# Four of eight expert pairs stored and fetched by index instead of three, and one weight piece sent in two transfers

## The diff under test

Four pairs are stored instead of three (`STORED = 4`), and the adding of fetched rows stays in the sixth and the eighth pair (`ADD_AT`). The first piece of the FFN that goes into a slot freed by an FFN piece (the second up half of pair 1, which takes the slot of pair 0's first gate half) is sent in two transfers of 1 MB. The first waits for a new semaphore, raised after two of the eight k steps of pair 0's gate products; the second waits, as the whole did, until that gate half is used.

```diff
--- before.py
+++ after.py
@@ -30,7 +30,7 @@
 CAP = 64
 NE = NG * EPG
 PAIRS = NE // 2
-STORED = 3
+STORED = 4
 NO_ROW = 8192
 EPS = 1e-6
 HUGE = 1e30
@@ -79,6 +79,21 @@
 
     n = PIECES * l + i
     return [m for m in range(n) if SLOT_OF[m // PIECES][m % PIECES] == SLOT_OF[l][i]]
+
+
+def split_piece(l):
+
+    return next(i for i in range(ATT_PIECES + 1, PIECES) if SLOT_OF[l][i] == SLOT_OF[l][ATT_PIECES])
+
+
+def transfers(l, i):
+
+    return [PIECES * m + split_piece(m) for m in range(DEPTH)].count(PIECES * l + i) + 1
+
+
+def landed(l, i):
+
+    return 16 * (sum(transfers(*divmod(m, PIECES)) for m in earlier(l, i)) + transfers(l, i))
 
 
 SM_GAIN = 0
@@ -179,7 +194,7 @@
     th_ready=PAIRS, act_ready=PAIRS, act_turned=PAIRS, actT_ready=PAIRS, pick_turned=PAIRS - STORED,
     pickT_ready=PAIRS - STORED, y_act=PAIRS, y_dve=PAIRS, scattered=4 * (PAIRS - STORED),
     added=4 * (PAIRS - STORED), weighted=1, dest_ready=1, y_stored=16 * STORED, yg_in0=32, yg_in1=32, yg_added=4,
-    nx_sq=2, nx_half=1, nx_ms=2, nx_rstd=2, nx_xn=2, nx_xn_dve=1, nx_turned=3, nx_hT_dve=3, nx_hT_act=4, ple_q=4, ple_kept=2, ple_z=2, ple_th=4,
+    nx_sq=2, nx_half=1, nx_ms=2, nx_rstd=2, nx_xn=2, nx_xn_dve=1, nx_turned=3, nx_hT_dve=3, nx_hT_act=4, ple_q=4, ple_kept=2, gate_half=1, ple_z=2, ple_th=4,
     ple_x=4)
 
 
@@ -347,7 +362,7 @@
             xg_ready th_ready act_ready act_turned actT_ready pick_turned pickT_ready y_act y_dve
             scattered added weighted dest_ready y_stored yg_in0 yg_in1 yg_added
             nx_sq nx_half nx_ms nx_rstd nx_xn nx_xn_dve nx_turned nx_hT_dve nx_hT_act
-            ple_q ple_kept ple_z ple_th ple_x padded fin_half fin_sum fin_rstd fin_x fin_dve fin_act""".split()
+            ple_q ple_kept gate_half ple_z ple_th ple_x padded fin_half fin_sum fin_rstd fin_x fin_dve fin_act""".split()
         s = {n: sem("l_" + n) for n in names}
         over = [{n: sem(f"l{l}_" + n) for n in "over_ld over_g over_t over_a over_y over_x over_l over_r over_h".split()}
                 for l in range(DEPTH)]
@@ -382,6 +397,13 @@
         def load_piece(sp, l, i):
             src = piece_src(l, i)
             before = earlier(l, i)
+            if transfers(l, i) == 2:
+                to, of = (v.rearrange("p (a k n) -> p a k n", a=2, n=512) for v in (home(l, i), src))
+                sp.wait_ge(s["gate_half"], cum(l, "gate_half", 1))
+                sp.dma_start(to[:, :, 0:2, :], of[:, :, 0:2, :]).then_inc(slot_in[SLOT_OF[l][i]], 16)
+                sp.wait_ge(piece_used, before[-1] + 1)
+                sp.dma_start(to[:, :, 2:4, :], of[:, :, 2:4, :]).then_inc(slot_in[SLOT_OF[l][i]], 16)
+                return
             if before:
                 sp.wait_ge(piece_used, before[-1] + 1)
             sp.dma_start(home(l, i)[:, 0:src.shape[1]], src).then_inc(slot_in[SLOT_OF[l][i]], 16)
@@ -476,7 +498,7 @@
                         m.then_inc(s["nx_turned"], 1)
 
             def arrived(i):
-                pe.wait_ge(slot_in[SLOT_OF[l][i]], 16 * (len(earlier(l, i)) + 1))
+                pe.wait_ge(slot_in[SLOT_OF[l][i]], landed(l, i))
 
             def turn(event, src):
 
@@ -832,6 +854,8 @@
                                    w2[:, a, kp, :], start=(k == 0), stop=(k == KT - 1))
                         if kp == KT // 2 - 1:
                             m.then_inc(piece_used, 1)
+                        elif j == 0 and b == 0 and k == 1:
+                            m.then_inc(s["gate_half"], 1)
 
                 if scatters:
                     pe.wait_ge(s["added"], cum(l, "added", 4 * (j - STORED - 1)))
@@ -1587,7 +1611,7 @@
                 if STORED <= j + 1 < PAIRS:
                     make_pickw(j + 1)
 
-            ADD_AT = (STORED + 2, STORED + 4)
+            ADD_AT = (STORED + 1, STORED + 3)
             for j in range(PAIRS):
                 activate(j)
             add_scattered(PAIRS - 1)
```

## What the kernel has to compute

```python
def hierarchical_moe(h, w_rg, b_rg, w_re, b_re, w_gate, w_up, w_down):
    ...
    tv, ti = lax.top_k(within, TOP_K_IN_GROUP)
    ew = jax.nn.softmax(tv, axis=-1) * gw
    ...
    for g in range(N_GROUPS):
        gate_g = jnp.where((gsel == g)[:, None], local, 0.0).astype(tok.dtype)
        sl = slice(g * EXPERTS_PER_GROUP, (g + 1) * EXPERTS_PER_GROUP)
        a = jax.nn.silu(jnp.einsum('td,edh->teh', tok, w_gate[sl])) * jnp.einsum('td,edh->teh', tok, w_up[sl])
        y = y + jnp.einsum('teh,ehd->td', a * gate_g[..., None], w_down[sl])
```

## The kernel as it stood

| what | value |
|---|---|
| median of 3 runs | 846.44 us (846.41 to 848.15) |
| the profiled execution's own time, its span | 848.07 us, 846.3 us |
| TensorE busy (PE) | 816.4 us, 96% of the span |
| VectorE, ScalarE, GpSimd busy | 32%, 18%, 2% |
| DMA queue of the weights (q1) | 254.72 MB, 72.8% of 16 engines' span |
| store and projection queue (q10) | 5.24 MB, 1.6% |
| indexed fetches (q0) | 1.46 MB, 0.5% |
| starts of pairs 0 to 7, first layer | 176.69, 201.82, 226.78, 251.75, 276.94, 305.55, 334.18, 362.81 us |
| start of the eighth pair, second layer | 776.05 us |
| last up half of the eighth pair, first layer | issued at 337.7 us, 33.9 us to landing |
| TensorE clock granted | 0.998 of full speed |

### Its profile

How to read it: one execution, slowest core, us unless ns; L and a number is a source line. 1 busy time by engine, 2 the same in 40 slices (tenths; PEclk the granted TensorE clock), 3 DMA queues, 4 the chain that set the end, 5 groups by cost and what they waited for, 6 DMA issues and landing times.

```text
span 846.3 us, 10194 instructions
## 1 busy us (share of the span) xinstructions
PE 816.4 (96%) x4164; PEld 440.2 (52%) x4164; DVE 270.0 (32%) x862; ACT 148.4 (18%) x402; POOL 18.5 (2%) x25
## 2 busy tenths in 40 slices
PE   5999999999999999999999999998999999999996
PEld 4888564444444434434488865544443344434342
DVE  2410592232121233233242118714211222413234
ACT  2010392200001000001211008702000010000111
POOL 0000000000001010000000000000000000100000
PEclk9999999999999999999999999999999999999999
DMA  9985315849999999999535832094999999999901
GB/s 379 385 316 194 133 54 198 329 189 425 426 431 425 427 425 425 430 427 422 210 145 199 351 137 101 1 379 168 372 424 430 428 422 431 424 426 427 415 9 50
DMA packets 21201, 262.10 MB, mean 310 GB/s; under 512 B 3005, under 2 KB 3005, under 8 KB 5536
## 3 DMA queue, kind: packets, MB, share of 16 engines
q1 hardware_dynamic: 18848, 254.72, 72.8%
q10 hardware_dynamic: 1152, 5.24, 1.6%
q0 software_dynamic: 1152, 1.46, 0.5%
HBM read 259.95 MB, written 4.19 MB: 312 GB/s over the span
## 4 chain that ended last, share of the span: by engine, by line
PE 92%; DVE 3%; issue 2%; ACT 2%; DMA 1%; POOL 0%; POOLq 0%; DVEq 0%; ACTq 0%
PE ps L831 26%; PE ps L870 13%; PE ps L505 12%; PE ps L785 7%; PE ps L698 7%; PE ps L512 5%; PE ps L924 5%; PE ps L794 4%; PE ps L651 2%; PE ps L764 2%; PE ps L527 1%; PE ps L677 1%; PE ps L568 1%; PE ps L636 1%; PE ps L805 1%
## 5 line engine op out<-in xcount | busy, mean ns | idle before, releaser
L831 PE MATMUL ps<-ring,work 128*64 128x512 f32 x736 | 160.7, 592 | 0.0
L831 PEld LDWEIGHTS ps<-ring,work 128*64 128x64 f32 x736 | 52.7, 137 | 104.1 <-issue 103.6
L505 PE MATMUL ps<-hT,ring 128*128 128x256 f32 x464 | 102.8, 384 | 1.2 <-DVE hT L1230 1.2
L505 PEld LDWEIGHTS ps<-hT,ring 128*128 128x128 f32 x464 | 88.9, 193 | 14.6 <-issue 2.4
L785 PEld LDWEIGHTS ps<-work,hT 128*128 128x128 f32 x512 | 59.0, 191 | 13.2 <-issue 13.2
L785 PE MATMUL ps<-work,hT 128*128 128x128 f32 x512 | 62.6, 278 | 1.7 <-DVE work L1477 1.7
L870 PE MATMUL ps<-ring,work 128*64 128x512 f32 x288 | 64.0, 596 | 0.0
L698 PE MATMUL ps<-ring,hT 128*128 128x512 f32 x128 | 57.2, 597 | 0.0
L924 PE MATMUL ps<-ring,hT 128*128 128x512 f32 x128 | 55.4, 592 | 0.0
L870 PE MATMUL ps<-work 128*64 128x512 f32 x224 | 49.8, 595 | 0.0
L1017 ACT ACTIVATE work<-work 128x128 f32<-128x128 f32 x96 | 42.8, 449 | 11.7 <-DVE work L1305 11.7
(11 more groups left out here) (208 smaller groups left out, 747.3 us busy)
## 6 DMA issues: line engine op xcount, KB each, us to landing
ring<-w_expert_up_dram SPq DMA_DIRECT2D x24, 2048.0 KB, 22.7
ring<-w_expert_gate_dram SPq DMA_DIRECT2D x22, 2048.0 KB, 19.7
ring<-w_expert_down_dram SPq DMA_DIRECT2D x18, 2048.0 KB, 28.5
work<-w_expert_down_dram SPq DMA_DIRECT2D x14, 2048.0 KB, 22.3
ring<-w_in_dram SPq DMA_DIRECT2D x10, 2048.0 KB, 11.8
costs<-w_expert_gate_dram SPq DMA_DIRECT2D x6, 2048.0 KB, 25.8
ring<-w_out_dram SPq DMA_DIRECT2D x4, 2048.0 KB, 8.7
work<-w_expert_gate_dram SPq DMA_DIRECT2D x4, 2048.0 KB, 19.4
```

Of the source, the lines that this page charges most:

```text
L505: m = mm(ps[:, bank, c:c + SEQ], w[:, k, col:col + P], hT[:, k, :], start=(k == 0), stop=(k == KT - 1))
L831: m = mm(ps[a * CAP:(a + 1) * CAP, b, :], xg[:, k, a * CAP:(a + 1) * CAP], w2[:, a, kp, :], start=(k == 0), stop=(k == KT - 1))
```

## A guess before measuring

The later of TensorE and the full transfers decides: of 3.6 us saved per layer only margins of about 0.5 and 1.1 us are kept, giving 844.8 us, between 842.9 and 846.8; 839.2 if nothing else bound.

## Timing with the edit

The kernel needs nearly the same time, 0.25% more.

The kernel takes 849.36 us (median of 11 runs, 847.22 to 850.66) against 846.47 us before (11 runs, 846.41 to 848.49). The ratio is 1.0025, 95% interval 1.0014 to 1.0036: slower, and outside the range that was forecast.

What follows compares the result with a forecast made beforehand.

Steps and rivals of the forecast that it cites:

- TensorE's work: Expert pairs of each layer: fifth pair drops from 28.61 to 25.19 us, fourth loses two transposes, 0.2 us; 3.6 us per layer.
- The fourth store and its fetch: Transfers, each layer: one more 512 KB store, 1.2 us at 427 GB/s, and about 0.25 MB more to fetch, 0.6 us.
- The margins of that half: Eighth pair's last up half: landing before use by 1.5 us (first layer), 0.9 (second); about 1.1 and 0.5 us kept.
- The full stretch can begin sooner by the eighth of the gate and up products, 1.7 us: Split piece, each layer: first half no longer waits for 13.73/8, 1.7 us; net, late pieces land 0.1 to 0.4 us later.
- waits in pairs 7 and 8 alone: TensorE, each layer: once the margins are used up, it begins to wait for weights in pairs 7 and 8.
- the early half brings nothing: Slower side: this, or store and fetch costing the full queues 3 us a layer, ends at 847.3 us; chance of slower 0.09.
- the 164 GB/s read there: Queues when the split piece is issued: they move only 164 GB/s, so the full stretch can begin sooner.

## Review

### Why the prediction was wrong

The kernel was forecast at 844.8 us, 1.6 us faster, and took 849.36, 2.9 us slower. About 1.7 us of that is the change; the rest, by the groups of times, is that more of the runs after fell on a slow start of the program (1.8 us when both profiled executions are brought to the same start).

**What held.** TensorE's work shrank as forecast: the fifth pair fell from 28.61 to 25.18 us, and the sixth began 3.65 us sooner after the layer's first gate product, where 3.6 was forecast. The fourth store and its fetch were put at 1.8 us of transfers per layer; with the weight piece whole in both kernels, storing and fetching the fourth pair made the last up half of the eighth pair land 1.6 us later in the first layer and 1.8 in the second. The margins of that half were put at about 1.1 and 0.5 us once the weight load is counted. It landed 2.2 and 1.3 us later with the change and the experts of the two layers took 0.9 and 0.8 us longer, which leaves margins of 1.3 and 0.5.

**The step that failed.** "The full stretch can begin sooner by the eighth of the gate and up products, 1.7 us": I read this as 1.7 us by which all later weights land sooner, enough to pay for the store and the fetch. It paid next to nothing. With the split undone alone, four pairs still stored, the kernel took 848.0 us, not the 852 that the step implies (1.7 us a layer more than with the split), and the last up half landed at 196.5 and 197.2 us after the layer's first gate product, against 197.1 and 196.9 with the split. Three things stand in the place of the 1.7 us:

- Sent as two halves, one of them early, the piece put almost nothing ahead. The down half right behind it came, in the mean of the 16 parts in which each transfer reports its end, at 16.0 us in the first layer and 15.8 in the second; with the piece whole at its old moment at 15.9 in both; with the whole piece at the early moment at 14.6 and 14.9. In the first layer the engines were busy 70% of the first 11 us in place of 59%, for the same 222 to 223 GB/s.
- The stretch was not full enough to carry a head start. Issued whole and early, the piece put the transfers 1.3 us ahead, and then, 19 to 27 us after the first gate product, they moved 397 GB/s in place of 428 in the first layer and 412 in place of 430 in the second, where a single piece was under way before the next was issued. At the last up half 0.5 and 0.6 us were left in the mean of the parts.
- A piece has landed when the last of its 16 parts has, and that one came 0.9 to 3.0 us after the mean. With the whole early piece the last up half landed 0.8 us sooner in the first layer and no sooner in the second, where the last part lagged by 2.5 us in place of 1.8; the kernel took 847.73 us.

Both halves issued at the old moment, with four pairs stored, took 850.91 us, 1.0 us more than the whole piece at equal start. How much of that is the cut is open, as the second half is then issued 0.7 us later than the whole piece was.

The Trainium skill, "DMA: Bandwidth & Descriptors", section "Bandwidth", gives for loads issued from GpSimd 341 GB/s at 1 MB and 425 GB/s at 16 MB in one transfer. These loads are issued from SyncE, but the trace agrees in direction: over those 11 us the engines moved 223/0.70 = 319 GB/s per busy share with the two 1 MB halves, 222/0.59 = 376 with the whole 2 MB piece and 273/0.74 = 369 with the whole piece issued early. The same page's section "Rules for kernel authors" asks for 1 MiB or more in each DMA for the most bandwidth. The halves are just that size, and the trace shows that one of 2 MB still did better.

**The main cause** of the slower time is therefore the weight transfers, which had only 1.3 and 0.5 us to spare before: the store and the fetch of a fourth pair cost them 1.6 and 1.8 us in the two layers and the split piece returned next to none of it, so TensorE's saved work turned into waits for the last up halves of the sixth, seventh and eighth pair, 1.56, 1.22 and 0.55 us in the first layer. The number that shows it: with TensorE's work reduced just so, but the fourth pair's outputs neither stored nor fetched and the piece whole, the kernel took 845.16 us; the store and the fetch bring it to 848.0, the split to 849.36. Once the uneven start of the profiled executions is taken out these are 844.3, 847.8 and 848.3 us, so the store and the fetch cost 3.5 us and the split 0.5, as far as one execution of each kernel tells.

**Smaller misses.** I looked for waits in pairs 7 and 8 alone; the longest wait stood in pair 6. Its last up half had 3.9 us before (landing at 311.9 us, use at 315.85), but counted from the layer's first gate product TensorE came 3.65 us sooner to it and the piece 2.1 us later. And the side by which the kernel could be slower, "the early half brings nothing", is what happened. It was given too little chance, since the 164 GB/s read there told that the transfers had room at that moment, not that what starts sooner stays ahead. It was also added up wrongly: 1.8 us later in each layer, against margins of 1.1 and 0.5, is 0.7 and 1.3 us of waiting, or 848.4 us, not the 847.3 that was given.

**What stays open.** Why one part of a transfer lags behind the others isn't shown, nor why two halves do less than one whole piece: only half of the bytes went early, and each byte took more engine time, and no run parts the two. Runs of 8 KB in place of 4 KB moved 241 and 252 GB/s in the first 11 us at a share of 0.75 and 0.74 and brought the mean of the parts of the last up half to 194.7 and 194.6 us, 0.4 to 0.5 us sooner than with the change. It still landed later, at 197.7 and 197.6 us, since its last part came 3.0 us after the mean in place of 1.9. Nor is it explained why kernels with four stored pairs spread by 2.8 to 4.2 us from run to run, when the slow start is worth 1.6 to 2.1 us.

### What to carry to other kernels

When an engine and the transfers run neck and neck, write both clocks down piece by piece: landing against use, from the first piece to the last. Work taken from the engine is worth only the smallest margin among the late pieces, and every byte added ahead of them is paid in full.

A head start for a queue is worth its time only if the queue stays fed until the piece that binds. Look for the thinnest place in between, the longest gap between two issues, before counting it. And price the cut: one transfer in two is not free, even at 1 MB each and onto all partitions (about 0.5 us here at equal start). Bytes moved don't tell when a piece lands; the last of its parts does.

### What the runs showed of the hardware that was not expected

- The first 48 products of the program took 10.60 us in some executions and 12.17 to 12.71 in others, same code. In the window from 14 to 17 us 13 products ran in one and 7 in the other, with a granted clock of 1.00 written for both. Of the eight profiled executions, the four with the slow start belong to the upper times of their kernel and the four with the fast one to the lower. It gives the kernel before a second level 1.6 us and more above its 846.5 us, which is as much as the change itself costs.
- Two transfers of 1 MB kept the engines busy for 0.07 to 0.11 of 11 us more than one of 2 MB, for the same bytes or 7 GB/s more. In runs of 8 KB a 1 MB transfer landed 4.9 us after its issue, in runs of 4 KB 5.8 to 6.4 us.
- More bytes moved did not mean an earlier landing. With 8 KB runs the first 11 us of the first layer moved 241 GB/s against 222 before, yet the down half behind the split piece landed 18.5 us after the first gate product against 17.2. The mean of its 16 parts came 0.4 us sooner than before (15.5 against 15.9 us), but the last came 3.0 us after it.
- The mean of the parts repeats far better than the landing: for the last up half it was 193.6 to 193.7 us in both layers of the three kernels in which three pairs' outputs are stored, while the landing lay between 194.9 and 196.1 us.
